# The output projection's last two tiles, taken together with one half of the tokens first

**Profiler page.** How to read it: one execution, slowest core, us unless ns; L and a number is a source line. 1 busy time by engine, 2 the same in 40 slices (tenths; PEclk the granted TensorE clock), 3 DMA queues, 4 the chain that set the end, 5 groups by cost and what they waited for, 6 DMA issues and landing times.

```text
span 2433.9 us, 40722 instructions
## 1 busy us (share of the span) xinstructions
PE 2308.1 (95%) x14828; PEld 2045.4 (84%) x14828; DVE 1640.8 (67%) x2357; ACT 1236.7 (51%) x1731; POOL 74.9 (3%) x143
## 2 busy tenths in 40 slices
PE   3999998999999999999999999999999999999999
PEld 2888987888887888879888889889888898898888
DVE  7888676667778887676576565755766666566665
ACT  4445466454445445565454455546544555465443
POOL 0100000000000010000000000000000000000000
PEclk9999998999999999999999999999999999999999
DMA  8876564536666874645345545333555453334553
GB/s 324 295 280 225 199 208 148 191 139 219 261 229 220 287 275 169 225 157 195 134 173 188 191 157 184 112 122 141 188 190 190 141 210 119 107 137 174 198 186 108
DMA packets 74826, 461.97 MB, mean 190 GB/s; under 512 B 8448, under 2 KB 8592, under 8 KB 28464
## 3 DMA queue, kind: packets, MB, share of 16 engines
q1 hardware_dynamic: 53712, 383.28, 43.8%
q0 software_dynamic: 19376, 72.00, 8.3%
q10 hardware_dynamic: 1584, 4.62, 0.5%
HBM read 458.82 MB, written 1.05 MB: 189 GB/s over the span
## 4 chain that ended last, share of the span: by engine, by line
PE 83%; DVE 5%; ACT 5%; issue 4%; DVEq 2%; DMA 1%; ACTq 1%
PE ps L716 20%; PE ps L442 16%; PE ps L444 15%; PE ps L443 15%; PE ps L718 10%; DVE wlo L1580 1%; ACT whi L1060 1%; DMA adat<-in_ada 1%; PE ps L550 1%; PE ps L532 1%; PE ps L564 1%; PE ps L597 1%; ACT set_a L1108 0%; PE ps L511 0%; ACT merged L1174 0%
## 5 line engine op out<-in xcount | busy, mean ns | idle before, releaser
L1580 DVE TENSOR_TENSOR wlo<-raw,whi 128x2048 fp32r<-128x2048 f32 x360 | 823.8, 2291 | 232.5 <-ACT whi L1060 213.9
L1060 ACT ACTIVATE whi<-raw 128x2048 fp32r<-128x2048 f32 x359 | 686.2, 1913 | 223.9 <-PE ps L444 220.5
L716 PE MATMUL ps<-hx,whi 128*128 128x512 f32 x2112 | 751.1, 400 | 7.7 <-DVE hx L1684 6.6
L718 PE MATMUL ps<-hx,wlo 128*128 128x256 f32 x2112 | 593.9, 281 | 0.0
L716 PEld LDWEIGHTS ps<-hx,whi 128*128 128x128 f32 x2112 | 398.1, 188 | 107.8 <-DVE hx L1684 7.3
L442 PE MATMUL ps<-hx,whi 128*128 128x256 f32 (+1 forms) x1424 | 420.7, 295 | 5.4 <-DVE hx L1684 5.0
L443 PE MATMUL ps<-hx,whi 128*128 128x256 f32 (+1 forms) x1424 | 405.9, 285 | 0.0
L444 PE MATMUL ps<-hx,wlo 128*128 128x256 f32 (+1 forms) x1424 | 405.5, 285 | 0.0
L718 PEld LDWEIGHTS ps<-hx,wlo 128*128 128x128 f32 x2112 | 400.1, 189 | 2.1
L442 PEld LDWEIGHTS ps<-hx,whi 128*128 128x128 f32 (+1 forms) x1424 | 275.9, 194 | 15.7 <-issue 8.4
L443 PEld LDWEIGHTS ps<-hx,whi 128*128 128x128 f32 (+1 forms) x1424 | 276.2, 194 | 4.7 <-issue 4.3
(11 more groups left out here) (279 smaller groups left out, 3043.4 us busy)
## 6 DMA issues: line engine op xcount, KB each, us to landing
raw<-in_w SPq DMA_DIRECT2D x360, 1024.0 KB, 4.8
adat<-in_ada POOLq DMA_DIRECT2D x128, 512.0 KB, 4.7
raw<-in_ada SPq DMA_DIRECT2D x4, 512.0 KB, 8.2
blk<-in_block POOLq DMA_DIRECT2D x2, 990.5 KB, 5.6
x<-in_x POOLq DMA_DIRECT2D x1, 1024.0 KB, 9.9
raw<-in_ada ACTq DMA_DIRECT2D x2, 512.0 KB, 14.7
set_b<-in_ada SPq DMA_DIRECT2D x2, 512.0 KB, 12.5
set_b<-in_ada ACTq DMA_DIRECT2D x2, 512.0 KB, 18.5
```

The costliest lines, as they stand in the source:

```text
L716: mm(ps[:, bank + i, :].rearrange("p (a s) -> p a s", a=2), whi[:, slot, col:col + P], hx[:, :, k, :], start=(k == 0), stop=False)
L718: last = mm(ps[:, bank + i, 0:S], wlo[:, slot, col:col + P], hhi[:, k, :], start=False, stop=(k == KD - 1))
L1060: A(whi[:, slot, :], raw[:, slot, :], ACT.Copy).then_inc(*T.counts("hi_ready"))
L1580: tt(wlo[:, slot, :], raw[:, slot, :], whi[:, slot, :].bitcast(F32), ALU.subtract)\
```

**Old kernel.**

| | before |
|---|---|
| median of three runs | 2439.74 us (2437.07 to 2439.97) |
| profiled execution | 2435.48 us |
| its span on the core | 2433.9 us |
| TensorE matmuls busy | 2308.1 us (95%) |
| TensorE weight loads busy (beside the matmuls) | 2045.4 us (84%) |
| VectorE busy | 1640.8 us (67%) |
| ScalarE busy | 1236.7 us (51%) |
| DMA | 461.97 MB, 190 GB/s on the mean |

**Reference program.**

```
# first block, each layer
y = merged @ w_out                                  # 256x1024 @ 1024x1024
x = x + 1.0 * (1 + gate) * rms_norm(y, g_post)
h = rms_norm(x, g_pre) * (1 + scale) + shift        # for the feed-forward that follows
# second block, each layer
x = x + mixed @ w_out[l]
h = rmsnorm(x, ffn_norm[l])
```

**Modification.** TensorE first waits for both tiles C and D. It then does the four blocks in the order `ALONG`: (0,0) from C, (0,1) from D, (1,0) from C, (1,1) from D. The two blocks of the first token half are announced as `bank_done`, the two of the second as `tile_used`. ScalarE and VectorE follow the same order. `midway`, ScalarE's split of F, stands behind the third count instead of the second, since C is released only by the third block. This holds for both blocks of the network.

```diff
@@ output_projection on TensorE
-                for c_ in range(2):
-                    slot = tile()
-                    rows(slot, 1, c_, 0).then_inc(*T.counts("bank_done"))
-                    rows(slot, 1, c_, 1).then_inc(*T.counts("tile_used"))
+
+                slots = [tile(), tile()]
+                for t, c_ in ALONG:
+                    last = rows(slots[c_], 1, c_, t)
+                    if t == 0:
+                        last.then_inc(*T.counts("bank_done"))
+                    else:
+                        last.then_inc(*T.counts("tile_used"))
@@ sublayer_end on ScalarE, in the plain and in the other branch
-                        if i == 1 and midway:
+                        if i == 2 and midway:
                             midway()
@@ output_projection on ScalarE
-                sublayer_end(plain, ACROSS, ("bank_done", "tile_used", "bank_done", "tile_used"), split_ahead)
+                sublayer_end(plain, ALONG, ("bank_done", "bank_done", "tile_used", "tile_used"), split_ahead)
@@ output_projection on VectorE
-                sublayer_end(plain, ACROSS, ("bank_done", "tile_used", "bank_done", "tile_used"))
+                sublayer_end(plain, ALONG, ("bank_done", "bank_done", "tile_used", "tile_used"))
```

**Forecast.** TensorE, with 83% of the span, was taken to bound the kernel. Stalls 5.30, F's split 0.10 and 1.98, and clock 1.71 made 9.1 us on 2439.74: 2448.8 us, range 2442 to 2453.

**Outcome.** New time over old: 1.0044, so close to no change.

The changed kernel takes 2448.64 us in the median of 6 runs (2445.96 to 2452.47), beside 2438.4 us for the kernel before in the same comparison (6 runs). The ratio is 1.0044, with a 95% interval of 1.0032 to 1.0056: slower by 10.2 us. A second comparison on another occasion gave 1.0046 (1.0032 to 1.0059). The profiled execution has a span of 2446.1 us, 12.2 us more than before.

What follows compares the result with a forecast made beforehand.

Steps and rivals of the forecast that it cites:

- What bounds the kernel: Whole kernel: 83% of the span on TensorE, so a wait it gains is paid unless it was already waiting there.
- Part 1, both tiles first: Output projection: TensorE waits for D's low part before C, 2.21 us per second-block pass, 0.44 per first-block pass; 5.30 in all.
- Part 2, the blocks' order: Output projection: the same 48 matmuls with three changes of buffer cost 0 (bounds 0 and 0.1 us).
- Part 3, F's split: ScalarE's split of F one block later: second block 0.99 us per pass, first 0.1 in both; T: last addition's start.
- What the order was to give: After the output projection: first token half complete 2.71 us sooner, gaining 0 (bounds 0 and a gain of 0.3 per pass).
- Rival (a): Second block's tail term is not paid and the clock doesn't fall: 5.4 us, 2445.1; chance 0.15.
- The clock: TensorE behind the second block's two stalls: one fall to 1.2 GHz, from 10 in 18 gaps; 1.7 us (bounds 0 and 3.4).
- rival (e): The page's rule: stalls and tail as forecast, no clock fall; 7.4 us, 2447.1; chance 0.2.
- rival M: Repeated filled-stall run: clock falls only move elsewhere, ratio 1.0045 again with as much low clock; no chance given.
- (b): Before tile C: D is there in time, stalls are 0, 2.1 us remain, 2441.8; chance 0.05.
- (c): Whole kernel faster, as later events move against the clock's falls: 2434 us or less; chance 0.03.
- (d): More falls, one after each stall and one or two in longer tails: 12.5 to 14.2 us, 2452 to 2454; chance 0.15.

Runs made afterwards that it cites:

- the seventh kernel: Changed kernel, but VectorE lets GpSimd go on (load and selection) only behind the whole sublayer end; 2448.41 us in one execution.
- the third kernel: Changed kernel with TensorE waiting for D behind the first block and the squares of x ahead of F's split in the second block; ratio 1.0000.
- The kernel with everything together: Changed kernel with later wait for D, squares ahead of F's split, table load behind splits, one first-block square ahead and F's split behind next sublayer's begin; 1.0004.
- second: Changed kernel, but in the second block ScalarE squares the first half of x and makes its root before splitting F; ratio 1.0031.
- fifth: Kernel before, with only TensorE's wait for both C and D ahead of C's first matmul added; ratio 1.0044.

**Why the prediction was right, point by point.**

The forecast was 2448.8 us and +9.1 us; measured were 2448.64 and +10.2. That the times agree to 0.2 us is luck: the base, 2439.74, was 1.3 us above the 2438.4 of the later comparison, and the growth was 1.1 us too small. The stalls and the tails were forecast in place and cause; two sizes were off, D's low part and the number of falls.

**What bounds the kernel.** It held: in the two profiled executions the four places make up the whole growth of the span, and what changed elsewhere cancels out.

**Part 1, both tiles first.** 0.44 us were forecast for the first block and measured in each pass; 2.21 for the second block, and 2.66 and 2.21 measured. The first pass's 0.45 us more are outside the stated bounds of 2.15 and 2.29. The step that failed took D's low part to be as long as C's; it measured 2.73 us instead of 2.29. The trace of the kernel before had the slow low part too, but at E's, hidden behind the running blocks, and I did not ask what made it slow. GpSimd's timeline shows what came beside it, in the kernel before and in the changed one, and the seventh kernel shows that this is the cause:

```profile
1726.33 1.57 POOL L2225 TENSOR_SCALAR_AFFINE_SELECT blk<-blk 128x512 f32<-128x512 f32 x1 [5.76 <-DMA blk<-in_block]
```

```profile
1725.62 0.63 POOL L2229 TENSOR_SCALAR_AFFINE_SELECT blk<-blk 128x512 f32<-128x512 f32 x1 [4.51 <-DMA blk<-in_block]
```

The selection comes when a DMA lands, not when VectorE is free. The low part that is already running then keeps its 2.29 us; the one that starts beside the selection takes 2.72 or more. In the kernel before the selection came 1.2 us into D's low part: D's kept its length, the selection's row is 1.57 us, and E's low part was the slow one. In the changed kernel it came 0.05 us ahead of D's, took 0.63 us, and D's was slow. Which one it meets is not fixed: the kernel with the filled stall had a slow D in one execution (C 3.40 us behind B) and a slow E in the other (2.94). A slow E had slack; with the new wait a slow D has none.

**Part 2, the blocks' order.** 0 held: in the changed order the four blocks take 10.8 us wherever the clock stayed up, and 10.8 before.

**Part 3, F's split.** 0.99 us per pass in the second block, measured 0.99 and 0.99, step by step at the forecast places (split T - 2.73, squares T - 0.90, logarithms T + 0.85 and T + 2.52, take-up T + 4.42). In the first block 0.05 forecast, 0.04 and 0.03 measured. Rival (a) is out.

**What the order was to give.** 0 held in the third kernel. The kernel with everything together shows that 0.9 us per pass of the first block can be had when ScalarE is let at the finished half; here nothing in ScalarE's program used it. Whether the old order would give the same with such a square ahead was not tried.

**The clock.** In the two places this term was under-sized, by the number of falls and not by the price of one. I took 10 in 18 and one fall, 1.7 us. In five profiled executions with bare stalls (the changed kernel twice, and the second, fifth and seventh kernel of the experiments) the clock fell behind both stalls of the second block each time, 10 of 10, and the blocks took 12.2 to 12.4 us instead of 10.8, twice 13.7. That is 1.8 us per fall on the mean, 3.6 for two. (Read off the timeline, the idle stretches of 2.1 to 3.2 us in the kernel before are 17, 9 of them followed by a fall, not 18 and 10; the chance is the same.)

Why it was 10 of 10 here is open. It is not the length of the stretch or the dense work around it alone: each execution has two idle stretches of 2.87 us with gapless matmuls on both sides, at about 484 and 1179, and over the 13 profiles 18 of these 26 were followed by a fall. In the changed kernel the first was not and the second was (granted clock 1.00 and 0.69, third from the last):

```profile
483.90:486.70 2.80, 0.00 (x0) 0.00 (x0) 0.00 (x0) 2.71 (x4) 0.00 (x0) 1.00 0.21 85
486.75:491.75 5.00, 4.99 (x43) 4.74 (x44) 2.62 (x2) 0.39 (x1) 0.00 (x0) 1.00 0.01 3
1182.00:1187.00 5.00, 5.00 (x31) 4.35 (x32) 2.62 (x2) 0.38 (x1) 0.00 (x0) 0.69 0.00 0
```

The Trainium skill's rule (TensorE: Matmul & The Clock Gate, "HAM oscillation — how this bites in real kernels"), which lets such gaps pass, is contradicted here (rival (e)).

What the falls cost the median is open. Stalls and tails alone make 7.8 us, 10.2 and 11 were measured in two comparisons, the filled stall gave 11 and 7.5. The granted clock of every run gives an estimate of what the whole execution loses by it (span times one minus clock, the idle time at low clock counted in). It is 44.5 us on the mean of the changed kernel's 11 runs, 45.4 over 25 runs of the three timed kernels with bare stalls, 42.5 over the 18 runs with the stall filled, and 44.1 over 70 runs of the kernel before; the standard errors are 1.1, 0.7, 1.0 and 0.3. So the changed kernel as a whole hardly loses more clock than the kernel before, though two falls were added in these places; by the estimate a part of them, perhaps all, is made up elsewhere. One such exchange can be seen: the kernel before has a fall at 540, in the first block's tail (granted clock 0.52 from 540.0 to 543.5), and the changed one has none there (1.00):

```profile
540.00:543.50 3.50, 3.50 (x18) 3.40 (x17) 2.36 (x8) 3.29 (x8) 0.00 (x0) 0.52 0.00 0
```

```profile
540.50:544.00 3.50, 3.50 (x26) 3.17 (x25) 2.37 (x8) 3.31 (x8) 0.00 (x0) 1.00 0.00 0
```

That speaks for rival M, and it leaves 1 to 2 us of the 10.2 without an explanation. That the term of 1.7 us brought the sum close to the measured growth is therefore luck in part.

**Rivals (b), (c), (d).** D was not there in time, and the time did not fall. Rival (d) named a fall behind each stall, which came; its falls in the longer tails did not, and 2448.64 is under its 2452.

**What to carry to other kernels.**

Before two waits are put together, read when the second one's data is ready and what work of its consumer can stand in between; here one block of 2.7 us between the waits hid all of a delay of 2.2 to 2.7 us. When an order of completion changes, look for everything that hangs on a release that becomes later, the housekeeping on in-order engines above all: it can sit ahead of work that was ready. And an earlier result is worth nothing until its consumer's program takes it up earlier.

**What I had not expected of the hardware.**

The selection on GpSimd and the low part on VectorE hold each other up: 2.72 to 2.75 us instead of 2.29 for the low part that starts beside the selection. Of the 360 low parts of each of the 13 profiled executions nine have one such, and no other is longer than 2.31 us. In three of the other four the selection came within the last of a group of low parts and none was slowed; in the fourth, the seventh kernel, it came clear of them. The selection in turn takes 0.63 to 0.83 us where it came at most 0.25 us ahead of VectorE's next instruction, and 1.47 to 2.78 where it came within a low part. The Trainium skill (GPSIMD Engine Reference, "1. Specifications") says that GpSimd's SBUF interfaces are shared with VectorE and names contention with VectorE's instructions that have two SBUF inputs, as this one has; the trace agrees that the two hold each other up, and no run here varies the inputs.

In the place ahead of C, a stretch of 2.5 to 3.0 us without a matmul was followed by 1.2 GHz in 10 of 10 cases, one of 1.12 us in 0 of 2, and a long one filled with idle matmuls for 2.2 us of it in 0 of 4. One of 1.81 us, in the kernel with everything together, was followed by it in 2 of 2. Elsewhere, over the 13 profiled executions, a stretch of 2.87 us was followed by it in 18 of 26 cases only, so these counts are of places and not of lengths.
